# RWKV-7 chunk steps: the identity added by VectorE, none for the first chunk, and the chain's products issued alternately

## What was changed

The identity part of M is no longer a matmul that opens the PSUM accumulation: M is now a single product per chunk and head, and VectorE adds the identity while it evicts M, where ScalarE copied it before. The eviction of W's first half moves from VectorE to ScalarE in return. For the first chunk, whose state is zero, the a part of W is left out: its copy by TensorE, its eviction, and the first 64 of its 128 columns in the product with `tri_t`. In the chain, the state and output products of a step are issued alternately by head (S, O, S, O) where they were issued S, S, O, O.

```diff
--- before.py
+++ after.py
@@ -541,9 +541,9 @@
         PR_DVE = steps("prep_dve", "d_r s_r d_k s_k kt km lw L rk ss " + RSQRT + " rsx K Lx kkn kka B ends A R d_v s_v bv")
         RW_PE = steps("rw_pe", "Vs A0 A1 Bs Ks " + lv("Y{0} X{0}") + " " +
                       "As AKV W0 W1 C M Q " + " ".join(f"S{c}" for c in range(1, NC_R - 1)) + f" O{NC_R - 1} back")
-        RW_ACT = steps("rw_act", "Vs Bs over2 Ks over4 over8 tz over16 over32 As W1 M gsq back")
+        RW_ACT = steps("rw_act", "Vs Bs over2 Ks over4 over8 tz over16 over32 As W0 W1 gsq back")
         RW_DVE = steps("rw_dve", "mB0 mK0 mB1 tt1 tt2 T1 mK1 " +
-                       lv("Y{0} X{0} T{0}").replace("Y2", "Y2 d_z").replace("Y4", "Y4 s_z").replace("Y16", "Y16 zz").replace(f" T{LEVELS[-1]}", "") + " AKV W0 C Q " +
+                       lv("Y{0} X{0} T{0}").replace("Y2", "Y2 d_z").replace("Y4", "Y4 s_z").replace("Y16", "Y16 zz").replace(f" T{LEVELS[-1]}", "") + " AKV C M Q " +
                        " ".join(f"S{c}" for c in range(1, NC_R - 1)) + " gmean gcen gvar gvar2 " + tagged("g_") +
                        " on o1 out")
         LORA_DVE = steps("lora_dve", "zero_y d s")
@@ -705,7 +705,7 @@
                                            odd if q else tri_over[at, c32(c)], start=True, stop=True)
                 mm.then_inc(RW_PE.mark(f"X{m}"), 1)
                 if m == LEVELS[-1]:
-                    for c in range(NC_R):
+                    for c in range(1, NC_R):
                         for hs in HEADS:
                             mm = pe.matmul(work[2][hs, c64(c)], ar[hs, c, 0], ident[hs, hs], start=True, stop=True)
                     mm.then_inc(RW_PE.mark("As"), 1)
@@ -726,13 +726,13 @@
             for half in range(2):
                 for c in range(4 * half, 4 * half + 4):
                     for h, hs in enumerate(HEADS):
-                        mm = pe.matmul(work[1 + half][hs, (c % 4) * P:(c % 4 + 1) * P], tri_t[hs, c64(c)], ask[hs, c],
-                                       start=True, stop=True)
+                        cols = slice(0 if c else 64, P)
+                        mm = pe.matmul(work[1 + half][hs, (c % 4) * P + cols.start:(c % 4 + 1) * P], tri_t[hs, c64(c)],
+                                       ask[hs, c, cols], start=True, stop=True)
                         pe.matmul(work[3][over(h), c64(c)], nk[hs, c, 1], v_t[hs, c64(c)], start=(c == 0),
                                          stop=False)
                 mm.then_inc(RW_PE.mark(f"W{half}"), 1)
             yield 2
-            need(RW_DVE, "W0")
             need(RW_ACT, "W1")
             hold()
             for c in range(NC_R):
@@ -746,29 +746,26 @@
             mm.then_inc(RW_PE.mark("C"), 1)
             for c in range(1, NC_R - 1):
                 for hs in HEADS:
-                    pe.matmul(work[1][hs, c64(c)], ident[hs, hs], ident[hs, hs], start=True, stop=False)
-                for hs in HEADS:
-                    mm = pe.matmul(work[1][hs, c64(c)], ans[hs, c, 0:64], b_t[hs, c64(c)], start=False, stop=True)
+                    mm = pe.matmul(work[1][hs, c64(c)], ans[hs, c, 0:64], b_t[hs, c64(c)], start=True, stop=True)
             mm.then_inc(RW_PE.mark("M"), 1)
             for c in range(1, NC_R):
                 for hs in HEADS:
                     mm = pe.matmul(work[2][hs, c64(c)], ans[hs, c, 0:64], nb[hs, c, 1], start=True, stop=True)
             mm.then_inc(RW_PE.mark("Q"), 1)
             yield 2
-            need(RW_ACT, "M")
-            need(RW_DVE, "Q")
             for c in range(1, NC_R):
                 old = slice((c % 2) * 64, (c % 2) * 64 + 64)
                 old = nk[:, 0, 0] if c == 1 else st[:, old]
                 need(RW_DVE, f"S{c - 1}" if c > 1 else "Q")
                 hold()
                 if c < NC_R - 1:
-                    for hs in HEADS:
+                    for h, hs in enumerate(HEADS):
                         mm = pe.matmul(work[0][hs, c64(c)], step_s[hs, c64(c)], old[hs, :], start=True, stop=True)
+                        pe.matmul(work[3][over(h), c64(c)], step_o[hs, c64(c)], old[hs, :], start=False, stop=False)
                     mm.then_inc(RW_PE.mark(f"S{c}"), 1)
-                for h, hs in enumerate(HEADS):
-                    mm = pe.matmul(work[3][over(h), c64(c)], step_o[hs, c64(c)], old[hs, :], start=False,
-                                   stop=c == NC_R - 1)
+                else:
+                    for h, hs in enumerate(HEADS):
+                        mm = pe.matmul(work[3][over(h), c64(c)], step_o[hs, c64(c)], old[hs, :], start=False, stop=True)
                 if c == NC_R - 1:
                     mm.then_inc(RW_PE.mark(f"O{c}"), 1)
                 if c in PREP_PE_AT:
@@ -875,14 +872,14 @@
         def rwkv_chunks_act(act, p, prep, take=lambda j: None, behind=lambda: None):
             need = lambda steps, name: act.wait_ge(steps.sem, steps.done(name, p))
             need(RW_PE, "As")
-            act.activation(ask[:, :, 0:64], tokens(work[2][:, :], 64), ACT.Copy).then_inc(RW_ACT.mark("As"), 1)
+            act.activation(ask[:, 1:NC_R, 0:64], tokens(work[2][:, 64:512], 64), ACT.Copy).then_inc(RW_ACT.mark("As"), 1)
             run(prep, 1)
+            answers = ans.rearrange("p c t -> p (c t)")
+            need(RW_PE, "W0")
+            act.activation(answers[:, 64:512], work[1][:, 64:512], ACT.Copy).then_inc(RW_ACT.mark("W0"), 1)
             need(RW_PE, "W1")
-            act.activation(ans[:, 4:8].rearrange("p c t -> p (c t)"), work[2][:, :], ACT.Copy)\
-               .then_inc(RW_ACT.mark("W1"), 1)
+            act.activation(answers[:, 512:1024], work[2][:, :], ACT.Copy).then_inc(RW_ACT.mark("W1"), 1)
             take(K_)
-            need(RW_PE, "M")
-            act.activation(step_s[:, 64:448], work[1][:, 64:448], ACT.Copy).then_inc(RW_ACT.mark("M"), 1)
             run(prep, 5)
             take(V_)
             run(prep, 2)
@@ -1041,13 +1038,13 @@
             done = lambda ins, name: ins.then_inc(RW_DVE.mark(name), 1)
             need(RW_PE, "AKV")
             done(dve.tensor_copy(ask[:, :, 64:128], tokens(work[3][:, :], 64)), "AKV")
-            run(prep, 1)
-            need(RW_PE, "W0")
-            done(dve.tensor_copy(ans[:, 0:4].rearrange("p c t -> p (c t)"), work[1][:, :]), "W0")
-            run(prep, PREP_DVE_OPS[0] - 1)
+            run(prep, PREP_DVE_OPS[0])
             need(RW_PE, "C")
             done(dve.tensor_tensor(nk[:, 0:NC_R - 1, 0, :], tokens(work[0][:, 0:448], 64),
                                    spread(ends[:, 0:NC_R - 1], NC_R - 1, 64), ALU.mult), "C")
+            need(RW_PE, "M")
+            done(dve.tensor_tensor(tokens(step_s[:, 64:448], 64), tokens(work[1][:, 64:448], 64),
+                                   repeat(c_rwkv[:, CR_EYE:CR_EYE + 64], NC_R - 2), ALU.add), "M")
             need(RW_PE, "Q")
             done(dve.tensor_tensor(tokens(step_o[:, 64:512], 64), tokens(work[2][:, 64:512], 64), ar[:, 1:8, 1, :],
                                    ALU.add), "Q")
```

## The program it belongs to

```python
def _rwkv7_scan(r, w, k, v, a_vec, b_vec):          # 16 heads, N = 64, T = 512
    def step(S, inp):
        r_t, w_t, k_t, v_t, a_t, b_t = inp
        sa = jnp.einsum('bhij,bhj->bhi', S, a_t)
        S = S * w_t[:, :, None, :] + sa[..., None] * b_t[:, :, None, :] + v_t[..., None] * k_t[:, :, None, :]
        return S, jnp.einsum('bhij,bhj->bhi', S, r_t)
    S0 = jnp.zeros((Bsz, H, N, N), jnp.float32)
    _, o = lax.scan(step, S0, xs)
...
def first_block(x, w_in, ...):
    proj = jnp.einsum('btd,dc->btc', h, w_in[l])
    rw = _token_shift(proj[..., :RWKV_COLS], shift_mu[l])
    o_rwkv, v_first = _rwkv7_branch(rw, ...)        # the scan above, then a norm per head and a gate
    o_hgrn = _hgrn2_branch(proj[..., RWKV_COLS:], ...)
    y = jnp.einsum('btc,cd->btd', jnp.concatenate([o_rwkv, o_hgrn], axis=-1), w_out[l])
    return _layer_norm(ALPHA * h + y, ...)
...
def reference(x, ...):
    x = first_block(x, ...)                         # RWKV-7 and HGRN-2 side by side
    return second_block(x, ...)                     # an MLA layer, then a differential-attention layer
```

## The kernel as it stood

| What | Value |
|---|---|
| Measured time, median of 3 | 3179.82 us (3178.53 to 3179.99) |
| The profiled execution's own time | 3179.27 us |
| Its span | 3177.4 us |
| TensorE matmuls busy | 3114.0 us, 98% of the span |
| VectorE busy | 1533.2 us, 48% |
| ScalarE busy | 791.8 us, 25% |
| GpSimd busy | 2058.7 us, 65% |
| Chain that ended last, by engine | PE 92%, DVE 5%, the rest 1% or less each |
| TensorE waits listed from 90 to 650 us (the RWKV pairs) | one, 0.6 us |

### One profiled run, no edit

One profiled execution on the slowest core, in us unless ns is written; L12 is line 12 of the kernel. 1 busy time (PEld: TensorE's weight loads), 2 busy tenths in 40 slices (PEclk: granted clock), 3 DMA queues, 4 the chain that ended last, 5 costly groups with the idle time before them and its releaser, 6 DMA issues.

```text
span 3177.4 us, 59585 instructions
## 1 busy us (share of the span) xinstructions
PE 3114.0 (98%) x19810; PEld 2490.7 (78%) x19810; DVE 1533.2 (48%) x3018; ACT 791.8 (25%) x1532; POOL 2058.7 (65%) x3460
## 2 busy tenths in 40 slices
PE   7999999999999998999999999999999999999999
PEld 6777777778888786788777777888888888888777
DVE  4555555556566765611467764143344334423600
ACT  2233222233232202300244452021112112111300
POOL 6555555578787695987634335887666666666575
PEclk9999999999999998999999999999999999999999
DMA  4222221232222232333211112332222222222142
GB/s 146 66 61 61 61 61 55 61 91 79 73 79 79 67 93 70 86 92 93 78 32 43 43 43 61 97 94 83 80 73 73 86 76 76 79 79 76 57 126 86
DMA packets 459570, 239.56 MB, mean 75 GB/s; under 512 B 27901, under 2 KB 456120, under 8 KB 458936
## 3 DMA queue, kind: packets, MB, share of 16 engines
q1 hardware_dynamic: 455656, 232.19, 25.1%
q10 hardware_dynamic: 3792, 5.58, 0.5%
HBM read 233.52 MB, written 4.19 MB: 75 GB/s over the span
## 4 chain that ended last, share of the span: by engine, by line
PE 92%; DVE 5%; issue 1%; ACT 1%; SPq 1%; DMA 0%; DVEq 0%; ACTq 0%; PEldq 0%
PE proj L340 25%; PE proj L341 24%; PE proj L342 24%; PE work L2519 2%; PE work L2114 2%; PE work L2107 1%; PE work L340 1%; PE work L342 1%; PE work L341 1%; PE work L690 1%; PE work L704 1%; PE work L1251 1%; PE work L1480 1%; PE work L1494 1%; PE work L1468 0%
## 5 line engine op out<-in xcount | busy, mean ns | idle before, releaser
L316 POOL TENSOR_SCALAR w_hi<-raw_weights 128x256 fp32r<-128x256 f32 x1728 | 734.1, 451 | 1095.6 <-DMA raw_weights<-w_in 371.2
L320 POOL TENSOR_TENSOR w_lo<-raw_weights,w_hi 128x256 fp32r<-128x256 f32 x1728 | 1341.1, 807 | 0.0
L340 PE MATMUL proj<-x_hi,w_hi 128*128 128x512 f32 x2976 | 1220.5, 410 | 12.5 <-DVE x_lo L1751 6.7
L341 PE MATMUL proj<-x_lo,w_hi 128*128 128x512 f32 x2976 | 1179.2, 396 | 0.0
L342 PE MATMUL proj<-x_hi,w_lo 128*128 128x512 f32 x2976 | 1178.6, 396 | 0.0
L340 PEld LDWEIGHTS proj<-x_hi,w_hi 128*128 128x128 f32 x2976 | 561.0, 189 | 161.8 <-issue 26.7
L342 PEld LDWEIGHTS proj<-x_hi,w_lo 128*128 128x128 f32 x2976 | 560.1, 188 | 137.2
L341 PEld LDWEIGHTS proj<-x_lo,w_hi 128*128 128x128 f32 x2976 | 561.9, 189 | 119.3 <-issue 2.2
L340 PE MATMUL proj<-o_hi,w_hi 128*128 128x512 f32 x256 | 103.5, 404 | 3.4 <-DVE o_lo L1137 3.2
L341 PE MATMUL proj<-o_lo,w_hi 128*128 128x512 f32 x256 | 102.0, 399 | 0.0
L342 PE MATMUL proj<-o_hi,w_lo 128*128 128x512 f32 x256 | 102.0, 398 | 0.0
(11 more groups left out here) (485 smaller groups left out, 3939.3 us busy)
## 6 DMA issues: line engine op xcount, KB each, us to landing
raw_weights<-w_in SPq DMA_DIRECT2D x260, 256.0 KB, 3.2
raw_weights<-b_w_in SPq DMA_DIRECT2D x256, 256.0 KB, 3.1
raw_weights<-a_w_in SPq DMA_DIRECT2D x100, 256.0 KB, 3.2
raw_weights<-w_out SPq DMA_DIRECT2D x64, 256.0 KB, 3.1
raw_weights<-a_w_out SPq DMA_DIRECT2D x64, 256.0 KB, 3.1
raw_weights<-b_w_out SPq DMA_DIRECT2D x64, 256.0 KB, 3.0
raw_weights<-a_w_kv_up SPq DMA_DIRECT2D x32, 256.0 KB, 2.9
mix<-x SPq DMA_DIRECT2D x4, 1024.0 KB, 8.6
```

Of the source, the lines that this page charges most:

```text
L316: pool.tensor_scalar(part(hi_v, s, q), part(raw_v, s, q), 1.0, 1.0, ALU.mult, ALU.mult).then_inc(hi_done, 1)
L320: pool.tensor_tensor(part(lo_v, s, q), part(raw_v, s, q), part(hi_v, s, q).bitcast(F32), ALU.subtract).then_inc(w_split, 1)
L340: pe.matmul(out, w_h, a_h, start=start, stop=False)
L341: pe.matmul(out, w_h, a_l, start=False, stop=False)
```

## Measured

The edit hardly moved the run time (-0.30%).

The changed kernel takes 3168.28 us, the median of executions from 3165.77 to 3169.98, beside 3178.66 us (3177.21 to 3179.99) for the kernel before in the same comparison: 10.4 us less by the medians. The ratio on record, 0.9970 with a 95% interval of 0.9961 to 0.9979, stands for 9.5 us, between 6.7 and 12.4 us; the quotient of the two medians is 0.9967. Compared again, side by side with the kernel before at 3177.19 us (3172.11 to 3180.97), it takes 3169.44 us (3166.38 to 3171.68): 7.75 us less, 0.9975 (0.9965 to 0.9986).

The account below looks back on a forecast made before the run. TensorE was taken as the limit in the RWKV chunk steps, busy 98% of the span; 0.92 us saved per head pair, 7.4 us for eight, gave 3172.4 us, range 3169.8 to 3175.0.

Parts of the forecast that it names:

- Main cause of the gain: M step of each RWKV head pair: half of its 1.41 us on TensorE, 0.70 us, is identity and goes away.
- First chunk: RWKV pairs, TensorE: dropping the first chunk's answer copies saves 0.12 us, W's product at 64 columns 0.10 us per pair.
- Together 0.92 us per pair, 7.4 us for eight.: TensorE time saved in the RWKV chunk steps: identity 0.70, first chunk's copies 0.12, W's narrower product 0.10 us per pair.
- idle time of 0.6 us: TensorE's only idle time in the RWKV stage, read as a sign that TensorE is the limit there.
- Alternating order: Chain's state and output products: brings about nothing, as they already start 0.01 us apart and all four tiles run together.
- Evictions: VectorE gains a 0.5 us add, loses a 0.7 us copy, has 0.87 us to spare; ScalarE's two copies fit.
- The feared wait of the chain behind the added VectorE operation: Added operation queues ahead of the Q add, chain waits about 1 us in eight pairs: 3181 us; slower given 0.03.

## Review

### Why the prediction was wrong

The forecast was 3172.4 us with a range of 3169.8 to 3175.0; the time is 3168.28 us, below the range. The direction and the mechanism held, and the main terms of the sum did; the sum was too small, and the range was taken too narrow around it. Of the 4.1 us between forecast and time, about 1.2 us are the base (3179.82 us against 3178.66 us for the kernel before in the comparison), 0.7 us, by the first traces, the part of the program that was changed, and 2.3 us what lies ahead of it and behind it.

**Main cause of the gain: right.** The RWKV part is the stretch of the eight head pairs, from the first pair's first product to the last pair's last transposes. The forecast said that TensorE is the limit there and that half of the 1.41 us M step, 0.70 us in each of eight pairs, is identity that need not be there. M lasts 0.70 us after the change. With the identity alone put back on TensorE it lasts 1.40 us, the RWKV part goes from 551.9 to 557.8 us and the time from 3168.28 to 3173.48 us. So 5.2 to 5.9 us of the gain come from the identity's records, forecast at 5.6.

**First chunk: right by its records, and more came with it.** Forecast were 0.12 us for the copies and 0.10 us for W's narrower product. In the first pair the copies went from 0.96 to 0.85 us; W, from the projection ahead of it to the one behind it, went from 127.47 - 125.24 = 2.23 us to 126.13 - 124.01 = 2.12 (timelines of TensorE, before and then after):

```profile
125.24 0.40 PE L342 MATMUL proj<-x_hi,w_lo 128*128 128x512 f32 x1
...
127.47 0.50 PE L340 MATMUL proj<-x_hi,w_hi 128*128 128x512 f32 x1
```
```profile
124.01 0.40 PE L342 MATMUL proj<-x_hi,w_lo 128*128 128x512 f32 x1
...
126.13 0.50 PE L340 MATMUL proj<-x_hi,w_hi 128*128 128x512 f32 x1
```

That is 0.22 us per pair, 1.8 us in all. With this part alone put back, the RWKV part was 2.8 us longer, 0.75 us of it one idle time of TensorE.

**The step that failed in the sum: "Together 0.92 us per pair, 7.4 us for eight."** This sum counts records of TensorE alone. The RWKV part became 8.1 us shorter (560.0 to 551.9), and 8.5 us in second traces of both kernels. The forecast had read the idle time of 0.6 us in the RWKV part, but only as proof that TensorE hardly waits, and put its loss at nothing. It was 0.55 us in the middle of the products behind the first chunk's copies, and it went away with the change: both traces of the kernel before have it, the kernel with the first chunk's copies and columns put back has 0.75 us at the same line, and the changed kernel's two traces and the three kernels with another part undone have none. So it comes and goes with the first chunk's instructions; why is not shown. 7.4 + 0.55 leaves 0.15 us of the 8.1 unexplained, less than two traces of one kernel differ in this part, and in the second traces 0.25 us of the 8.5 is a wait for VectorE in the kernel before.

**Alternating order: right that it brings about nothing.** With the order of the chain's state products S and output products O put back to S, S, O, O, the RWKV part is 551.7 us beside 551.9, and a chain step lasts 0.28 us in both orders. The Trainium skill, in "TensorEngine Tiling (Array Packing)", Key Properties, says that different tiles can load weights and multiply in parallel; the trace agrees, since S and O products start 0.01 to 0.02 us apart in either order.

**Evictions: right that they cost nothing.** VectorE's last add before the chain (Q) ends 0.87 us ahead of it, before and after. With W's first half evicted by VectorE again, the RWKV part is 552.0 us. The feared wait of the chain behind the added VectorE operation, about 1 us per pair, did not come: in the changed kernel TensorE has no wait from 90 to 650 us. (Eight such waits on top of the forecast would be 3180.4 us; the forecast wrote 3181.)

**The step that failed in the range: the start (up to the first pair) and the rest (behind the last pair) taken as fixed.** The forecast subtracted 7.4 us from the 3179.82 us of three executions and gave the result 2.6 us to either side. The parts that the change does not touch move by more than that. The start of the first pair lay between 93.2 and 95.9 us in the traces of both kernels and of those with one part undone, and was 95.9 in the one the forecast rested on; the same kernel traced again had 94.4. Ahead of that start TensorE waits for the DMAs of `mix` and `lora`, where nothing was changed: 6.9 and 5.5 us in the first trace of the kernel before, 6.2 and 3.1 in its second, 6.3 and 4.7 in the changed kernel's first. What follows the RWKV part took 2518.6 to 2523.9 us. Of these 5.3 us 4.7 lie in one stretch of some 905 us between the HGRN-2 products and the MLA layer's; the granted clock was at its lower level, 1.2 GHz, for 44.4 us of it in the longest trace and for 37.6 us in the shortest. The kernel before alone took from 3172.11 to 3181.75 us, with medians of 3177.19 to 3178.66 us in later comparisons, already 1.2 to 2.6 us under the base of the forecast. Of the 10.6 us between the first two spans, 8.1 are the RWKV part, 1.2 the start and 1.3 the rest. The second comparison of the two kernels gives a gain of 7.75 us. So a gain of 8.1 to 8.5 us is shown in the part that was changed. The start's 1.2 us lie ahead of every changed instruction, and two traces of the kernel before differ there by 1.5 us; whether a part of the rest's 1.3 us belongs to the change stays open.

### What to carry to other kernels

Where TensorE never waits, count what its records occupy by the distance of their starts, and expect it back nearly in full (here 5.2 to 5.9 us for 5.6 counted). An identity that is added during an eviction that must happen anyway is free there as long as the eviction has slack (0.87 us here). A change of 0.3% is at the size of the scatter between executions, so compare the length of the changed part in the traces, take the base from more than three executions, and let the range of the forecast hold the scatter of everything else. Look at where a lone idle time stands before calling it negligible: it can leave with the instructions ahead of it.

### What the hardware showed unexpectedly

TensorE stood idle for 0.55 us in the middle of 64 dense small records, with no releaser named, at the same products in both traces of the kernel before. The DMA of the kernel before in the window from 474 to 484 us, in 40 slices of 0.25 us, and the line of its page on the instruction queue (packets, MB, share):

```profile
GB/s 344 344 285 51 0 0 0 0 0 0 0 0 0 0 0 0 0 66 0 0 0 0 0 0 0 0 0 0 0 0 0 0 0 0 0 0 0 66 0 0
```
```profile
q8 instruction: 97, 1.59, 0.2%
```

The first 66, at the 18th slice, 478.25 to 478.50 us, is one packet on the instruction queue, 2.1 to 2.4 us ahead of the start of the idle time (481.17 - 0.55 = 480.62). In the changed kernel such a packet comes in the same pair at 472.9 to 473.0 us and no idle time follows: the small records there end by 474.84, 1.8 to 1.9 us behind it. The Trainium skill, in "Runtime: NRT & Kernel Launch", Instruction fetch mechanics, says that instructions are fetched in 16 KiB blocks, the next while the current one is executed, and that the cost of crossing a block boundary is mostly hidden. The trace agrees on the size: 1.59 MB in 97 packets is 16.4 KB each. That the idle time is a fetch that came too late for 61 records in 2 us fits these numbers, but it is only argued: no run moved the block boundary alone, and the number of copies and the place of the instructions changed together.
